# A mixture-of-experts decoder layer: the first expert bias added on TensorE, Silu on ScalarE, and VectorE's work reordered

**Profile.** How to read it: one execution, slowest core, us unless ns; L and a number is a source line. 1 busy time by engine, 2 the same in 40 slices (tenths; PEclk the granted TensorE clock), 3 DMA queues, 4 the chain that set the end, 5 groups by cost and what they waited for, 6 DMA issues and landing times. The chain is left out here.

```text
span 2445.2 us, 33063 instructions
## 1 busy us (share of the span) xinstructions
PE 2136.6 (87%) x9378; PEld 1684.6 (69%) x9379; DVE 1860.5 (76%) x1893; ACT 1296.2 (53%) x1248; POOL 451.2 (18%) x374
## 2 busy tenths in 40 slices
PE   5868787975799999899999899999989999999980
PEld 2736466763587778787787778778867777888770
DVE  4576644456688797988878987898798898888895
ACT  2343523223556565656655655665566656555761
POOL 1000001006012211212211111311121222121313
PEclk8978788975799999999999999999999999999995
DMA  8222330357689798978987997998799998987997
GB/s 259 90 69 74 124 112 23 114 172 264 231 263 340 259 347 290 339 248 279 346 282 263 346 314 257 315 364 295 257 327 336 314 333 283 310 259 252 311 367 261
DMA packets 321005, 629.07 MB, mean 257 GB/s; under 512 B 26132, under 2 KB 37140, under 8 KB 320968
## 3 DMA queue, kind: packets, MB, share of 16 engines
q1 hardware_dynamic: 303128, 577.37, 68.3%
q0 software_dynamic: 15520, 47.01, 8.1%
q10 hardware_dynamic: 2320, 4.21, 0.5%
HBM read 587.16 MB, written 41.37 MB: 257 GB/s over the span
## 5 line engine op out<-in xcount | busy, mean ns | idle before, releaser
L1599 DVE TENSOR_TENSOR wlo<-rawB,whi 128x2048 fp32r<-128x2048 f32 x216 | 491.9, 2287 | 134.6 <-ACT whi L1042 134.2
L1599 DVE TENSOR_TENSOR wlo<-rawA,whi 128x2048 fp32r<-128x2048 f32 x219 | 498.6, 2287 | 86.1 <-ACT whi L1042 86.0
L2047 PE MATMUL bank<-whi,xTh 128*128 128x512 f32 x1152 | 459.9, 399 | 18.0 <-DVE wlo L1599 10.0
L1042 ACT ACTIVATE whi<-rawB 128x2048 fp32r<-128x2048 f32 x216 | 409.1, 1914 | 115.3 <-ACTq L1132 35.1
L1042 ACT ACTIVATE whi<-rawA 128x2048 fp32r<-128x2048 f32 x219 | 414.8, 1910 | 98.5 <-PE bank L2045 85.2
L2049 PE MATMUL bank<-whi,xTl 128*128 128x512 f32 x1152 | 452.9, 393 | 0.0
L2048 PE MATMUL bank<-wlo,xTh 128*128 128x512 f32 x1152 | 451.1, 392 | 0.0
L456 POOL DMA_INDIRECT acc_d<-y_sb,idx_s x52 | 97.9, 1883 | 1251.6 <-ACT y_sb L1173 1167.9
L2047 PE MATMUL bank<-whi,HTh 128*128 128x512 f32 x576 | 237.9, 413 | 39.0 <-DVE HTl L1681 39.0
L2047 PEld LDWEIGHTS bank<-whi,xTh 128*128 128x128 f32 x1152 | 216.9, 188 | 74.2 <-DVE wlo L1599 14.3
L2049 PEld LDWEIGHTS bank<-whi,xTl 128*128 128x128 f32 x1152 | 216.8, 188 | 50.0
(11 more groups left out here) (289 smaller groups left out, 3270.8 us busy)
## 6 DMA issues: line engine op xcount, KB each, us to landing
rawA<-in_expert_w_dram SPq DMA_DIRECT2D x219, 1024.0 KB, 7.7
rawB<-in_expert_w_dram SPq DMA_DIRECT2D x219, 1024.0 KB, 8.3
b1s<-in_expert_b_dram SPq DMA_DIRECT2D x148, 256.0 KB
rawA<-in_w_ada_dram SPq DMA_DIRECT2D x24, 1024.0 KB, 5.4
rawA<-in_w_in_dram SPq DMA_DIRECT2D x8, 512.0 KB, 6.1
rawA<-in_w_out_dram SPq DMA_DIRECT2D x4, 1024.0 KB, 6.2
T<-in_x_dram SPq DMA_DIRECT2D x16, 256.0 KB, 2.9
x_d<-T SPq DMA_DIRECT2D x16, 256.0 KB, 2.0
```

The source lines that it names most:

```text
L1042: A(unit_hi(v), src, ACT.Copy).then_inc(e_hi, 1)
L1599: V.tensor_tensor(unit_lo(v), (rawA if v % 6 < 3 else rawB)[:, v % 3, :], unit_hi(v).bitcast(f32), ALU.subtract).then_inc(e_lo, 1)
L2047: mm(dst, ah[:, k0 + k, :], wh, start=first, stop=False)
```

**Timings so far.**

| what | before |
|---|---|
| median time | 2447.22 us |
| the profiled execution | 2446.87 us, span 2445.2 us |
| TensorE busy | 2136.6 us (87%) |
| VectorE busy | 1860.5 us (76%) |
| ScalarE busy | 1296.2 us (53%) |
| GpSimd busy | 451.2 us (18%) |
| first product on the first block in w1 units (`whi`,`xTh`) | x1152, 32 for each pass, so 36 passes |
| high product on the second block in w1 units (`xTb`) | x512, 32 for each pass that has one, so 16 passes |
| weight loads of the experts | x438, 1024 KB each |
| broadcasts of the bias (`b1s`) | x148, 256 KB each |
| DMA, mean over the span | 257 GB/s |

**Computes.**

```python
def clamped_swiglu_expert(xb, w1, b1, w2, b2):      # w1 1024 x 2048, w2 1024 x 1024
    hgu = xb @ w1 + b1
    g, u = jnp.split(hgu, 2, axis=-1)
    g = jnp.minimum(g, SWIGLU_LIMIT)                # 7.0
    u = jnp.clip(u, -SWIGLU_LIMIT, SWIGLU_LIMIT)
    return ((u + 1.0) * (g * jax.nn.sigmoid(SWIGLU_ALPHA * g))) @ w2 + b2    # alpha 1.702
```

**Patch.** All experts' bias rows are loaded once, in two copies on 64 partitions, and split into high and low parts (`b1S`). For each pass a selector column `selc` has a one in the rows of the pass's expert. TensorE multiplies it, repeated over the columns of the stationary operand, with 512 columns of `b1S`, and accumulates the result into the bank, once for each chunk and block. The additions of the bias on VectorE and the broadcast loads go away, and the clamps of the first block read PSUM directly. ScalarE computes Silu(alpha g) in place of Tanh(alpha g / 2), which takes one product off VectorE; the constant factor goes into the routing weights (1/alpha in place of 0.5). The splits of the transposed hidden tiles move: the first from `v` 7 to `v` 6, the second from `v` 9 to `v` 8, with unit 10's low part moved behind the gated product of `v` 8.

```diff
-        b1s = sb("b1s", [P, 4, BANK], f32, held)
+        b1S = sb("b1S", [2 * E, 2 * FF], f32r, held)
...
+        selT = sb("selT", [2 * E, P], f32r, back)
+        selc = sb("selc", [2 * E, 2], f32r, back)
...
-            def b1_chunk(e, ch):
-                col = (ch % 2) * FF + (ch // 2) * BANK
-                eng.dma_start(b1s[:, ch, :], b1[0, ds(e, 1), col:col + BANK].to_broadcast([P, BANK]))\
-                   .then_inc(e_b1[ch % 2], 16)
-
...
-            for ch in range(4):
-                b1_chunk(0, ch)
+            for a in range(2):
+                eng.dma_start(b1r[E * a:E * a + E, :], b1[0]).then_inc(s_b1, 16)
...
                                 w_unit(ex if w < 12 else en, w % 12)
-                                if w in (11, 13, 15, 17):
-                                    ch = (w - 11) // 2
-                                    eng.wait_ge(e_t, 8 * p + 2 * ch + 2)
-                                    b1_chunk(en, ch)
...
             pool.wait_ge(s_b2d[1], 16 * TT)
             pool.wait_ge(s_pt, 1)
+            pool.wait_ge(s_sel, 1)
+            pool.tensor_copy(selc[:, 0:1], selT[:, 0:1]).then_inc(e_sel, 1)
...
                             pool.tensor_copy(idx_s[:, :], tab[:, ds(col, 2), 0].bitcast(u32)).then_inc(e_w, 1)
                             pool.tensor_copy(wcur[:, :], tab[:, ds(col, 2), 1].bitcast(f32)).then_inc(e_w, 1)
+                            pool.wait_ge(e_main, 8 * p + 8)
+                            pool.tensor_copy(selc[:, 0:1], selT[:, ds(p + 1, 1)]).then_inc(e_sel, 1)
...
                     act.wait_ge(s_o, 6 * TT)
+                    act.wait_ge(s_b1, 32)
+                    A(b1S[:, :], b1r[:, :], ACT.Copy).then_inc(s_b1h, 1)
...
                 inc = 3 - nb
                 at = lambda i, blk: 2 * i + (blk + 1) * inc
                 blocks = range(nb)
+
+                def hidden_high(i):
+
+                    act.wait_ge(e_htp, 4 * p + at(i, 0))
+                    A(HTh[:, 4 * i:4 * i + 4, :], bk[6][:, :].rearrange("p (k s) -> p k s", s=P),
+                      ACT.Copy).then_inc(e_hth, inc)
+                    if nb == 2:
+                        act.wait_ge(e_htp, 4 * p + at(i, 1))
+                        A(HTb[:, 4 * i:4 * i + 4, 0:HB],
+                          bk[7][:, 256 * i:256 * i + 256].rearrange("p (k s) -> p k s", s=HB),
+                          ACT.Copy).then_inc(e_hth, inc)
+
...
+                        if v == 6:
+                            hidden_high(0)
                         i = (v - 2) // 4
                         for blk in blocks:
                             n = rows_of(blk)
-                            act.wait_ge(e_g, 4 * p + at(i, blk))
-                            A(th[0:n, blk, :], g_sb[0:n, blk, :], ACT.Tanh, scale=ALPHA / 2).then_inc(e_th, inc)
+                            act.wait_ge(e_t, 8 * p + at(2 * i, blk))
+                            A(th[0:n, blk, :], g_sb[0:n, blk, :], ACT.Silu, scale=ALPHA).then_inc(e_th, inc)
                         continue
-                    if v in (7, 9):
-                        i = 0 if v == 7 else 1
-                        act.wait_ge(e_htp, 4 * p + at(i, 0))
-                        A(HTh[:, 4 * i:4 * i + 4, :], bk[6][:, :].rearrange("p (k s) -> p k s", s=P),
-                          ACT.Copy).then_inc(e_hth, inc)
-                        if nb == 2:
-                            act.wait_ge(e_htp, 4 * p + at(i, 1))
-                            A(HTb[:, 4 * i:4 * i + 4, 0:HB],
-                              bk[7][:, 256 * i:256 * i + 256].rearrange("p (k s) -> p k s", s=HB),
-                              ACT.Copy).then_inc(e_hth, inc)
                     if v == 8:
                         x_hi(p + 1, 0)
+                        hi(p, v + 3)
+                        hidden_high(1)
+                        continue
                     if v == 11:
...
-                V.tensor_scalar(pair[:, n, 1].bitcast(f32), flat4(w4), 0.5, None, ALU.mult)
+                V.tensor_scalar(pair[:, n, 1].bitcast(f32), flat4(w4), 1.0 / ALPHA, None, ALU.mult)
...
             V.tensor_scalar(pcol[:, 2:3], pcol[:, 2:3], float(2 * PER * E), None, ALU.add).then_inc(s_pcol, 1)
+            link(V.tensor_scalar(pcol[:, 4:5], pid, float(E), float(-E), ALU.is_ge, ALU.mult))
+            link(V.tensor_tensor(pcol[:, 4:5], pcol[:, 4:5], pid, ALU.add))
+            dve.wait_ge(s_b1h, 1)
+            V.tensor_tensor(b1S[E:2 * E, :], b1r[E:2 * E, :], b1S[E:2 * E, :].bitcast(f32), ALU.subtract)\
+             .then_inc(s_b1l, 1)
             dve.wait_ge(s_prow, 1)
             V.tensor_copy(pass_tab[:, :, :], bk[1][0:1, 0:3 * P].rearrange("p (c n) -> p c n", n=P)[:, :, 0:NPASS + 1])\
              .then_inc(s_pt, 1)
+            dve.wait_ge(s_tp2, 2 * TT)
+            for i in range(2):
+                dve.wait_ge(s_h2d[i], 16 * (TT // 2))
+            V.tensor_scalar(selT[:, :], bk[0][0:2 * E, 0:P], pcol[0:2 * E, 4:5], None, ALU.is_equal).then_inc(s_sel, 1)
+
             def lo(p, v):
 
...
 
-                def bias(ch, blk):
+                def clamp(ch, blk):
 
                     dst = (u_sb if ch % 2 else g_sb)[0:rows_of(blk), blk, :]
                     if blk == 0:
                         dve.wait_ge(e_main, 8 * p + at(ch, blk))
-                        dve.wait_ge(e_b1[ch % 2], 32 * p + 16 * (ch // 2 + 1))
-                        V.tensor_tensor(dst, bk[2 * (ch % 2)][:, :], b1s[:, ch, :], ALU.add).then_inc(e_t, inc)
+                        args = (dst, bk[2 * (ch % 2)][:, :])
                     else:
                         dve.wait_ge(e_fold, 6 * p + 6 + ch + 1)
                         V.tensor_tensor(dst, bk[2 * (ch % 2) + 1][0:HB, :], fold[:, ch % 2, :], ALU.add).then_inc(e_fsum, 1)
                         dve.wait_ge(e_fsum, 6 * p + 6 + ch + 1)
-                        V.tensor_tensor(dst, dst, b1s[0:HB, ch, :], ALU.add).then_inc(e_t, inc)
-                    dve.wait_ge(e_t, 8 * p + at(ch, blk))
+                        args = (dst, dst)
+                    if ch % 2:
+                        V.tensor_scalar(*args, LIMIT, -LIMIT, ALU.min, ALU.max).then_inc(e_t, inc)
+                    else:
+                        V.tensor_scalar(*args, LIMIT, None, ALU.min).then_inc(e_t, inc)
 
                 def y_sum(ch):
...
+
+                def hidden_low(i):
+
+                    dve.wait_ge(e_hth, 4 * p + at(i, 0))
+                    V.tensor_tensor(HTl[:, 4 * i:4 * i + 4, :], bk[6][:, :].rearrange("p (k s) -> p k s", s=P),
+                                    HTh[:, 4 * i:4 * i + 4, :].bitcast(f32), ALU.subtract).then_inc(e_htl, inc)
+                    if nb == 2:
+                        dve.wait_ge(e_hth, 4 * p + at(i, 1))
+                        V.tensor_tensor(HTb[:, 4 * i:4 * i + 4, HB:P],
+                                        bk[7][:, 256 * i:256 * i + 256].rearrange("p (k s) -> p k s", s=HB),
+                                        HTb[:, 4 * i:4 * i + 4, 0:HB].bitcast(f32), ALU.subtract)\
...
                                 dve.wait_ge(e_H, 4 * p + at(0, blk))
-                            bias(2 * i, blk)
-                            g = g_sb[0:rows_of(blk), blk, :]
-                            V.tensor_scalar(g, g, LIMIT, None, ALU.min).then_inc(e_g, inc)
-                    if v in (3, 7):
-                        for blk in blocks:
-                            n = rows_of(blk)
-                            dve.wait_ge(e_th, 4 * p + at(i, blk))
-                            V.scalar_tensor_tensor(g_sb[0:n, blk, :], th[0:n, blk, :], 1.0, g_sb[0:n, blk, :],
-                                                   ALU.add, ALU.mult).then_inc(e_gs, inc)
+                            clamp(2 * i, blk)
                     if v in (4, 8):
                         i -= 1
                         for blk in blocks:
                             n = rows_of(blk)
-                            bias(2 * i + 1, blk)
-                            V.tensor_scalar(u_sb[0:n, blk, :], u_sb[0:n, blk, :], LIMIT, -LIMIT, ALU.min,
-                                            ALU.max).then_inc(e_u, inc)
-                            dve.wait_ge(e_u, 4 * p + at(i, blk))
-                            dve.wait_ge(e_gs, 4 * p + at(i, blk))
-                            V.scalar_tensor_tensor(u_sb[0:n, blk, :], u_sb[0:n, blk, :], 1.0, g_sb[0:n, blk, :],
+                            clamp(2 * i + 1, blk)
+                            dve.wait_ge(e_t, 8 * p + at(2 * i + 1, blk))
+                            dve.wait_ge(e_th, 4 * p + at(i, blk))
+                            V.scalar_tensor_tensor(u_sb[0:n, blk, :], u_sb[0:n, blk, :], 1.0, th[0:n, blk, :],
                                                    ALU.add, ALU.mult).then_inc(e_H, inc)
-                    if v in (7, 9):
-                        i = 0 if v == 7 else 1
-                        dve.wait_ge(e_hth, 4 * p + at(i, 0))
-                        V.tensor_tensor(HTl[:, 4 * i:4 * i + 4, :], bk[6][:, :].rearrange("p (k s) -> p k s", s=P),
```

(47 more changed lines are left out.)

**Outcome.** The kernel now needs 1.3% more time.

The changed kernel takes 2480.16 us (median of 4 runs, 2477.18 to 2482.18) against 2447.29 us for the kernel before in the same session: a ratio of 1.0132, 95% interval 1.0115 to 1.015. It is slower by 33 us. Its profiled execution has a span of 2475.5 us against 2445.2 us, 30.3 us more.

The account below looks back on a forecast made before the run. The prediction took TensorE as the bound, in one-block passes partly VectorE's handing over of tiles. Its terms, 29 - 5 - 36 + 2 = -10 us, gave 2437 us, with 2408 to 2463 us as the range.

Parts of the forecast that it names:

- What bounds the kernel: In the 36 expert passes: TensorE, 1505 of 1600 us busy; in one-block passes partly how soon VectorE hands over tiles.
- The price of a bias matmul: On TensorE: 0.23 us each if the thin stationary operand costs no more, 48 us for 208.
- Two-block passes: The 16 passes with the extra block of 64 rows: nothing hides 1.8 us each, +29 us, less perhaps 5 us of waits.
- One-block passes: 20 passes of 38.6 us: about 3.6 us idle to be won, 0.9 us added; -1.8 us each taken, -36 us.
- The broadcasts of the bias: 1 MB of writes in each pass go, which keeps the DMA queues from becoming the next limit; no time given.
- The preparation: One-time copy, split and selector before the first pass: about 2 us added.
- The strongest way to the other side: VectorE didn't hold one-block passes; gaps close 1 us each, 48 us mostly stays: 2470 us; slower by over 0.2%: 0.27.

**Why the prediction was wrong.**

The prediction was 2437 us, faster, with 2408 to 2463 us as its range; the kernel takes 2480 us and is slower. The main cause is the price of the bias matmul. It contracts over 64 rows, between products that contract over 128. In the stream of products a weight load starts 0.23 us ahead of its matmul; the load of the bias matmul and that of the product behind it start only with their own matmuls. From the product before a bias matmul to the second product behind it TensorE took 1.09 us, where two steps of 0.23 us would be 0.46 us. So a bias matmul costs 0.62 us in place of 0.23 us, 126 us for the 208 of them in place of 48 us. With the same matmul padded by zeros to 128 rows, and nothing else changed but that bias rows and selector are prepared for 128 rows too, the kernel took 2429.3 us instead of 2480.2 us, and the kernel before 2444.4 us in the same session. That is the whole loss and more.

Step by step:

- **What bounds the kernel.** The prediction said TensorE, above all in the passes with two blocks. Right: such a pass was 58.00 of 58.00 us busy, and what was added to it (4 x 0.62 + 4 x 0.58 = 4.8 us) showed in full.
- **The price of a bias matmul.** It was taken as the 0.23 us between two like matmuls, "if the thin stationary operand costs no more". This step failed. It costs 0.62 us (0.58 us in the block of 64 rows). Thinness as such was not the reason: written out as a dense 64 x 128 operand it cost the same (2480.4 us), and an operand of 128 rows and 64 columns cost 0.23 us. The 64 rows among 128-row products were.
- **Two-block passes.** +1.8 us each, less 5 us in all, was forecast, 24 us net. They grew by 4.83 us each (58.29 to 63.12), 77 us. With the matmul padded to 128 rows they grew by 1.94 us, the forecast size.
- **One-block passes.** -1.8 us each was forecast, -36 us. They shrank by 2.37 us each (41.09 to 38.72), -47 us, in spite of dearer matmuls: 4 x 0.62 = 2.5 us were added, so 4.8 us of waiting went away, more than the 3.6 us that the prediction held to be there. Its 38.6 us for such a pass were read between two additions on VectorE, which follows TensorE at a varying distance (the first came 11.4 us after the pass's first product, the second 8.6 us after the next pass's); TensorE's own products of that pass took 41.4 us (1329.0 to 1370.4 us), near the average of 41.1 us. So the step had the right sign, from a pass that was read too short. And with the matmul padded to 128 rows these passes don't get shorter (38.69 us), and without any bias matmul hardly (38.46 us): another limit stands right behind.
- **The broadcasts of the bias.** That they go was to keep the DMA queues from becoming the next limit. Between 900 and 2350 us ScalarE's waits for weights rose all the same, from 20.7 us before to 27.5 us after, and to 44.4 us with the matmul padded to 128 rows, where in the third of three one-block passes in a row (44.9 us) the DMA engines were full. That the weights are the limit behind the one-block passes fits this, but it was not isolated.
- **The preparation.** 2 us were forecast; the first pass starts at 630.8 us before and 630.9 us after.
- **The strongest way to the other side.** It took the bias matmuls at the same 48 us, let only 1 us of waiting go in each one-block pass, and arrived at 2470 us. The waiting went nearly in full (TensorE idle for 67.3 us before and 12.2 us after, between 900 and 2350 us), and the kernel is slower all the same. The direction was right by the wrong mechanism.

With the true price the same sum would have been -10 + (126 - 48) = +68 us. The measured +33 us is less, since in one-block passes a dearer bias matmul fills time that TensorE would otherwise wait: there it costs nothing against the one padded to 128 rows (38.72 and 38.69 us). Of the 78 us that were overlooked, 51 us show in the kernel's time (2480.2 against 2429.3 us), nearly all in the two-block passes: 16 x (63.12 - 60.23) = 46 us.

The trace of the kernel before already held the sign. In a two-block pass four transposes over 64 rows follow four over 128, and the timeline of weight loads there reads:

```profile
1298.30 0.59 PEld L2063 LDWEIGHTS bank<-ident,u_sb 128*128 128x128 f32 x4
1299.05 0.32 PEld L2063 LDWEIGHTS bank<-ident,u_sb 64*128 64x128 f32 x4 [0.17 <-issue]
1299.44 0.19 PEld L2047 LDWEIGHTS bank<-whi,xTh 128*128 128x128 f32 x1
```

The first load over 64 rows comes after an idle gap of 0.17 us, put down to "issue", and the first load over 128 rows behind them starts only with its own matmul, at 1299.44 us. Among themselves the four loads over 64 rows have no gap, 0.32 us for all: here the change of the row count costs, and not the 64 rows as such. Once in a burst of short transposes that is little; at every chunk of every pass it decides the sign.

The Trainium skill has a rule for it, in "TensorEngine Tiling (Array Packing)", section "Key Properties": changing the tiling mode drains TensorE. The Trainium skill's section "Available Configurations", on the same page, lists configurations of 64 rows apart from those of 128 rows, and 128 x 64 apart from 128 x 128. That a matmul over 64 rows is such a change of mode is an inference of this text. With it the traces agree for rows: a gap on the way in and on the way out, 0.36 and 0.24 us on the weight loads. The drain itself is not seen in a trace, only those gaps. For columns they show no gap: at 128 rows, going to 64 columns and back cost the plain 0.23 us.

The parts that gave: Silu in place of Tanh and the new order of the hidden splits, with the bias left on VectorE, are worth 9 us (2435.1 against 2444.4 us), and cut the wait for the split hidden tile from 29.2 to 7.4 us; which of the two does it was not separated. Moving the bias to a 128-row matmul as well gives 2429.3 us, 6 us less, though single runs of the two overlap (2428.6 to 2436.7 and 2422.4 to 2431.7 us). It cuts the wait for the gated product from 25.5 to 2.7 us. By kinds of pass it is a trade: 20 one-block passes get shorter by 1.77 us each (40.46 to 38.69), 35 us in all, and 16 two-block passes longer by 1.93 us each (58.30 to 60.23), 31 us. So even at the price that the prediction took, moving the bias to TensorE is worth little in this kernel.

**What to carry to other kernels.**

When a small matmul is to be slipped into a stream of full ones, give it the stream's number of contraction rows, with zeros if need be: the 64 rows of zeros cost nothing here (0.23 us, as for a product with 128 rows of data), and a change of the row count is paid on both sides. Price an added instruction between its neighbours, and not by the repeat time of like ones: look in the trace for the nearest place where such a switch already happens. And sum such a change by kinds of pass, for one that is full pays all of it and one that waits may pay nothing.

**What the runs showed of the hardware.**

- A matmul over 64 contraction rows between matmuls over 128 rows (512 columns each, full clock) delays the stream by 0.62 us in place of 0.23 us, and the weight loads of both that matmul and the next start only with their own matmul. The "busy" share hides this, as TensorE counted 100% busy with 437 matmuls in 100 us where 454 had fitted into 98 us. Four 64-row transposes in a row show no gap among themselves (0.32 us for their four loads).
- A stationary operand repeated from one column by a stride of zero loads as fast as a dense one (0.18 us in both), and one of 64 columns at 128 rows doesn't disturb the stream.
- A clamp of 128x512 on VectorE took 0.43 us from SBUF and 0.68 us from PSUM, so fusing it with the read of the bank gave 0.43 us less than the addition and the clamp together, not 0.68 us.
